# Decoder layer on 8 cores: early own-row columns spread over key and value tiles, q turned in its result's bank, compression products in one bank

### What is the reference?

```python
h = rms_norm(x, attn_norm_g[layer])
(q_n, kc_n, vc_n, ks_n, vs_n, kw_n, vw_n, g_n,
 q_f, k_f, v_f, f_l, m_a, m_b) = jnp.split(h @ w_in[layer], offsets, axis=-1)
y_nsa = nsa_attention(...)   # compress_tokens: gelu(flat @ w1) @ w2, for keys and for values
y_fox = fox_attention(...)
merged = sigmoid(m_a) * (y_nsa @ w_branch_nsa) + sigmoid(m_b) * (y_fox @ w_branch_fox)
x = x + merged @ w_out
u, v = jnp.split(rms_norm(x, ffn_norm_g) @ w_up, 2, axis=-1)
x = x + (gelu(causal_dwconv(u)) * v) @ w_down
return rms_norm(x, final_norm_g)
```

### Which lines change?

The early own halves (88) are spread evenly behind the eight key halves and the 24 value halves after the front, so 2 or 3 each. q is transposed back into the bank of its own result (6 or 7) instead of bank 4, and that bank is handed on after the copy of the transposed q. Both compression products go to bank 4, each at its own columns, instead of taking turns in banks 6 and 7. The first value half waits for the compression's second GELU (`c1_ok`) in place of the last q.

```diff
-keys_ = sum(half_[0] == "key" for half_ in kv_halves_) - 1
-vals_ = sum(half_[0] == "val" for half_ in kv_halves_)
-Q_HALVES = 32
+wide_ = sum(half_[0] != "cmp" for half_ in kv_halves_)
 for half_ in kv_halves_:
     HALVES.append(half_)
-    if half_[0] == "key" and n_ < keys_:
-        HALVES += own_halves_[n_ * Q_HALVES // keys_:(n_ + 1) * Q_HALVES // keys_]
+    if half_[0] != "cmp":
+        HALVES += own_halves_[n_ * len(own_halves_) // wide_:(n_ + 1) * len(own_halves_) // wide_]
         n_ += 1
-    if half_[0] == "val":
-        more_ = own_halves_[Q_HALVES:]
-        HALVES += more_[m_ * len(more_) // vals_:(m_ + 1) * len(more_) // vals_]
-        m_ += 1
...
+    def cmp_result(i):
+        return pb[CMP_BANK][:, P * (i // 2):P * (i // 2) + 2 * GROUPS * N_CMP]
+    def bank_free(engine, r):
+        if 2 <= r < 6:
+            engine.wait_ge(q_kept, r - 1)
+        elif r >= 6:
+            engine.wait_ge(res_kept, r - 1)
...
         def own_half(n, j, half):
-                if r >= 2:
-                    pe.wait_ge(res_kept, r - 1)
+                bank_free(pe, r)
...
         def cmp_half(n, i, half):
-            if half == 0 and i % 2 == 0:
+            if half == 0 and i == 0:
                 pe.wait_ge(key_kept, 4)
-                pe.wait_ge(res_kept, r - 1)
+                pe.wait_ge(r_ok, 1)
...
         def val_half(n, i, half):
             if i == 0 and half == 0:
-                pe.wait_ge(q_kept, 4)
-                pe.wait_ge(logf_ok, 1)
+                pe.wait_ge(after_ok, 1)
+                pe.wait_ge(c1_ok, 2)
                 pe.wait_ge(key_kept, FRONT)
...
                 if n in TURN_Q:
-                    pe.wait_ge(res_kept, RES_OF["own", 4 * g + 3] + 1)
+                    pe.wait_ge(res_kept, g + 1)
-                    if g >= 1:
-                        pe.wait_ge(q_kept, g)
+                    bank = res_bank(4 * g + 3)[1]
                     for c in range(4):
-                        last = nc.tensor.transpose(pb[Q_BANK][:, c * Q:c * Q + Q], ...)
+                        last = nc.tensor.transpose(bank[:, c * Q:c * Q + Q], ...)
```

More of the change, by code:

```diff
@@ L73 @@
 kv_halves_, own_halves_ = both(KV_ORDER[FRONT:]), both(("own", j_) for j_ in range(EARLY_OWN))
-keys_ = sum(half_[0] == "key" for half_ in kv_halves_) - 1
-vals_ = sum(half_[0] == "val" for half_ in kv_halves_)
-Q_HALVES = 32
-n_, m_ = 0, 0
+wide_ = sum(half_[0] != "cmp" for half_ in kv_halves_)
+n_ = 0
 for half_ in kv_halves_:
     HALVES.append(half_)
-    if half_[0] == "key" and n_ < keys_:
-        HALVES += own_halves_[n_ * Q_HALVES // keys_:(n_ + 1) * Q_HALVES // keys_]
+    if half_[0] != "cmp":
+        HALVES += own_halves_[n_ * len(own_halves_) // wide_:(n_ + 1) * len(own_halves_) // wide_]
         n_ += 1
-    if half_[0] == "val":
-        more_ = own_halves_[Q_HALVES:]
-        HALVES += more_[m_ * len(more_) // vals_:(m_ + 1) * len(more_) // vals_]
-        m_ += 1
 EARLY_END = len(HALVES)
@@ L96 @@
 N_KV = len(HALVES) - N_RAW
-RESULTS = [(k_, i_) for k_, i_, h_ in HALVES if h_ == 1 and ((k_ == "own" and i_ % 4 == 3) or (k_ == "cmp" and i_ % 2 == 1))]
+RESULTS = [(k_, i_) for k_, i_, h_ in HALVES if h_ == 1 and k_ == "own" and i_ % 4 == 3]
 RES_OF = {r_: n_ for n_, r_ in enumerate(RESULTS)}
@@ L264, in build @@
     pb = [ctx.enter_context(nc.psum_tensor(f"bank{b}", [P, 512], F32)) for b in range(8)]
-    KEY_BANKS, VAL_BANKS, RES_BANKS = (0, 1), (2, 3, 4, 5), (6, 7)
+    KEY_BANKS, VAL_BANKS, RES_BANKS, CMP_BANK = (0, 1), (2, 3, 4, 5), (6, 7), 4
     SCORE_BANKS, PT_BANK, PV_BANK = (2, 3), 4, 5
     OUT_BANKS = DOWN_BANKS = (2, 3, 6, 7)
-    U_BANK, V_BANK, TURN_BANKS, Q_BANK = 0, 1, (4, 5), 4
+    U_BANK, V_BANK, TURN_BANKS = 0, 1, (4, 5)
     r_dram = nc.dram_tensor("r_dram", [HEADS, R_LEN], F32, kind="Internal")
@@ L296, in build @@
         sem(n) for n in ("ws_hi_ok", "ws_ok", "fl_ps", "fl_ok", "fz_ok", "fe_ok", "lf_ps", "logf_ok"))
-    ones_ok, cmp_ps, cmp_ok, pad_ok = sem("ones_ok"), sem("cmp_ps"), sem("cmp_ok"), sem("pad_ok")
+    ones_ok, c1_ok, cmp_ps, cmp_ok, pad_ok = (sem(n) for n in ("ones_ok", "c1_ok", "cmp_ps", "cmp_ok", "pad_ok"))
     score_done, logit_ok, max_ok, exp_done, p_ok = (
@@ L320, in ring2_slot, with res_bank @@
         return n % RING2, 16 * (n // RING2 + 1)
-    def res_bank(kind, i):
-        r = RES_OF["own", i | 3] if kind == "own" else RES_OF["cmp", i | 1]
+    def res_bank(i):
+        r = RES_OF["own", i | 3]
         return r, pb[RES_BANKS[r % 2]]
+    def cmp_result(i):
[5 more added lines that the diff above has]
+            engine.wait_ge(res_kept, r - 1)
     def key_bank(i):
@@ L385, in own_half @@
         def own_half(n, j, half):
-            r, bank = res_bank("own", j)
+            r, bank = res_bank(j)
             if half == 0 and j % 4 == 0:
                 pe.wait_ge(ho_ok, 1)
-                if r >= 2:
-                    pe.wait_ge(res_kept, r - 1)
+                bank_free(pe, r)
             pe.wait_ge(kv_lo, ORD[n] + 1)
@@ L394, in cmp_half @@
         def cmp_half(n, i, half):
-            r, bank = res_bank("cmp", i)
-            if half == 0 and i % 2 == 0:
+            if half == 0 and i == 0:
                 pe.wait_ge(key_kept, 4)
-                pe.wait_ge(res_kept, r - 1)
+                pe.wait_ge(r_ok, 1)
             slot, loaded = ring1_slot(n)
@@ L405, in cmp_half @@
                 tok = cmp_tok[:, :, part, :].rearrange("p g (c j) -> p g c j", j=CMP_STRIDE)
-                last = mm(bank[:, 0:2 * GROUPS * N_CMP].rearrange("p (g c) -> p g c", g=2 * GROUPS), ring1[slot][:, k * P:k * P + P],
+                last = mm(cmp_result(i).rearrange("p (g c) -> p g c", g=2 * GROUPS), ring1[slot][:, k * P:k * P + P],
                           tok[:, :, part:part + N_CMP, j], start=part == 0 and j == 0, stop=part == 1 and j == CMP_STRIDE - 1)
@@ L456, in run @@
                     g = TURN_Q[n]
-                    pe.wait_ge(res_kept, RES_OF["own", 4 * g + 3] + 1)
+                    pe.wait_ge(res_kept, g + 1)
                     if g == 0:
                         pe.wait_ge(ident_in, 32)
-                    if g >= 1:
-                        pe.wait_ge(q_kept, g)
+                    bank = res_bank(4 * g + 3)[1]
                     for c in range(4):
-                        last = nc.tensor.transpose(pb[Q_BANK][:, c * Q:c * Q + Q], q_tok[0:Q, c * P:c * P + P], ident[0:Q, 0:Q])
+                        last = nc.tensor.transpose(bank[:, c * Q:c * Q + Q], q_tok[0:Q, c * P:c * P + P], ident[0:Q, 0:Q])
                     last.then_inc(tq_done, 1)
@@ L527, in _ @@
         run(AFTER_AT, EARLY_END)
-        pe.wait_ge(res_kept, RES_OF["cmp", 3] + 1)
+        pe.wait_ge(c1_ok, 2)
         pe.wait_ge(w2_in, 32)
@@ L755, in take @@
                 act.wait_ge(kv_used, ORD[n] + 1)
-                g, src = i // 4, res_bank(kind, i)[1]
+                g, src = i // 4, res_bank(i)[1]
                 if g < 4:
@@ L764, in take @@
                 act.wait_ge(raw_used, ORD[n] + 1)
-                A(g_cmp[:, i // 2, :], res_bank(kind, i)[1][:, (i // 2) * GROUPS * N_CMP:(i // 2 + 1) * GROUPS * N_CMP], ACT.Gelu_apprx_tanh).then_inc(res_kept, 1)
+                A(g_cmp[:, i // 2, :], cmp_result(i)[:, (i // 2) * GROUPS * N_CMP:(i // 2 + 1) * GROUPS * N_CMP], ACT.Gelu_apprx_tanh).then_inc(c1_ok, 1)
             elif kind == "val" and i % 4 == 3:
@@ L782, in run @@
                     act.wait_ge(tq_done, g + 1)
-                    A(q_t[:, 4 * g:4 * g + 4, :].rearrange("p h q -> p (h q)"), pb[Q_BANK][:, 0:4 * Q], ACT.Copy).then_inc(q_kept, 1)
+                    A(q_t[:, 4 * g:4 * g + 4, :].rearrange("p h q -> p (h q)"), res_bank(4 * g + 3)[1][:, 0:4 * Q], ACT.Copy).then_inc(q_kept, 1)
         run(0, 1)
```

### What does the profiler show before the change?

The page is one execution under the profiler, slowest core; times in us unless marked ns, Lnnn a source line. Parts: engine busy times, 40 slices in busy tenths (PEclk is TensorE's granted clock), DMA queues, the critical chain, the costliest instruction groups (busy, mean ns, idle before and its releaser), DMA issues.

```text
span 1124.6 us, 12355 instructions; the slowest of 8 cores (1112.1 to 1124.6 us)
## 1 busy us (share of the span) xinstructions
PE 1042.3 (93%) x4644; PEld 687.3 (61%) x4644; DVE 716.0 (64%) x976; ACT 606.0 (54%) x760; POOL 15.9 (1%) x33
## 2 busy tenths in 40 slices
PE   4889899799999999999997999789999999999995
PEld 3666667576676676777774665455555555555553
DVE  3563433344444444444465998789989888888886
ACT  3733343234343434333244777787777667766774
POOL 1100000000000000000000000000000000000000
PEclk9999999999999999999997999899999999999998
DMA  8924556457666666222229999999999999999992
GB/s 263 276 97 142 184 166 208 155 180 194 189 191 195 179 197 198 72 85 66 78 97 313 339 344 336 346 346 335 344 337 344 338 341 344 338 337 348 336 352 104
DMA packets 50470, 270.78 MB, mean 241 GB/s; under 512 B 6272, under 2 KB 6528, under 8 KB 28201
## 3 DMA queue, kind: packets, MB, share of 16 engines
q1 hardware_dynamic: 46976, 256.40, 69.1%
q10 hardware_dynamic: 1805, 9.68, 2.7%
q0 software_dynamic: 1632, 3.94, 1.4%
HBM read 269.43 MB, written 0.56 MB: 240 GB/s over the span
## 4 chain that ended last, share of the span: by engine, by line
PE 47%; DMA 26%; DVE 17%; ACT 7%; issue 2%; ACTq 0%; DVEq 0%; SPq 0%
DMA ring<-in_w_up_v 11%; PE bank L373 10%; PE bank L374 10%; DVE w_lo L1146 10%; PE bank L375 10%; DMA ring<-in_w_own 4%; PE bank L443 3%; PE bank L444 3%; PE bank L445 3%; DMA ring<-in_w_val 3%; DVE w_lo L977 3%; DMA x<-in_x_all 2%; ACT w_hi L749 2%; DMA ring<-in_w_up_u 2%; PE bank L406 2%
## 5 line engine op out<-in xcount | busy, mean ns | idle before, releaser
L1146 DVE TENSOR_TENSOR w_lo<-ring,w_hi 128x1024 fp32r<-128x1024 f32 x328 | 383.0, 1219 | 58.2 <-ACT w_hi L860 57.1
L860 ACT ACTIVATE w_hi<-ring 128x1024 fp32r<-128x1024 f32 x328 | 331.3, 1053 | 72.7 <-DMA ring<-in_w_up_v 21.6
L977 DVE TENSOR_TENSOR w_lo<-ring,w_hi 128x1024 fp32r<-128x1024 f32 x152 | 185.1, 1224 | 203.6 <-ACT w_hi L749 202.9
L749 ACT ACTIVATE w_hi<-ring 128x1024 fp32r<-128x1024 f32 x152 | 159.7, 1057 | 214.4 <-PE bank L445 76.0
L373 PE MATMUL bank<-w_hi,ho_hi 128*66 128x512 f32 (+1 forms) x608 | 243.6, 401 | 10.5 <-DVE w_lo L977 5.7
L374 PE MATMUL bank<-w_lo,ho_hi 128*66 128x512 f32 (+1 forms) x608 | 240.2, 395 | 0.0
L375 PE MATMUL bank<-w_hi,ho_lo 128*66 128x512 f32 (+1 forms) x608 | 239.8, 394 | 0.0
L373 PE MATMUL bank<-h_hi,w_hi 128*128 128x512 f32 x256 | 115.9, 453 | 27.6 <-DVE h_lo L972 15.8
L373 PEld LDWEIGHTS bank<-w_hi,ho_hi 128*66 128x66 f32 (+1 forms) x608 | 83.0, 137 | 74.2 <-DVE w_lo L977 11.4
L375 PEld LDWEIGHTS bank<-w_hi,ho_lo 128*66 128x66 f32 (+1 forms) x608 | 83.1, 137 | 58.5 <-issue 1.0
L374 PEld LDWEIGHTS bank<-w_lo,ho_hi 128*66 128x66 f32 (+1 forms) x608 | 83.1, 137 | 53.9 <-issue 1.7
(11 more groups left out here) (200 smaller groups left out, 843.6 us busy)
## 6 DMA issues: line engine op xcount, KB each, us to landing
ring<-in_w_own SPq DMA_DIRECT2D x96, 512.0 KB, 5.0
ring<-in_w_up_u SPq DMA_DIRECT2D x44, 1024.0 KB, 26.8
ring<-in_w_up_v SPq DMA_DIRECT2D x44, 1024.0 KB, 25.3
ring<-in_w_down SPq DMA_DIRECT2D x44, 1024.0 KB, 25.8
ring<-in_w_key SPq DMA_DIRECT2D x32, 512.0 KB, 4.9
ring<-in_w_out SPq DMA_DIRECT2D x16, 1024.0 KB, 22.1
ring<-in_w_val SPq DMA_DIRECT2D x24, 512.0 KB, 5.2
ring<-in_w_bra SPq DMA_DIRECT2D x8, 1024.0 KB, 20.0
```

Of the source, the lines that this page charges most:

```text
L749: A(w_hi[b][:], ring1[slot][:], ACT.Copy).then_inc(kv_hi, 1)
L860: A(w_hi[b][:], ring2[slot][:, HALF * (n % 2):HALF * (n % 2) + HALF], ACT.Copy).then_inc(late_hi, 1)
L977: V.tensor_tensor(w_lo[b][:], ring1[ring1_slot(n)[0]][:], w_hi[b][:].bitcast(F32), ALU.subtract).then_inc(kv_lo, 1)
L1146: V.tensor_tensor(w_lo[n % SPLIT2][:], ring2[slot][:, HALF * (n % 2):HALF * (n % 2) + HALF], w_hi[n % SPLIT2][:].bitcast(F32), ALU.subtrac ...
```

### How fast was the old version?

| what | value |
|---|---|
| median of 3 runs | 1126.59 us (1125.26 to 1201.01) |
| the profiled execution | 1126.63 us, span 1124.6 us |
| spans of the 8 cores | 1112.1 to 1124.6 us |
| TensorE, matmuls | 1042.3 us busy, 93% |
| VectorE / ScalarE | 64% / 54% |
| granted TensorE clock, mean of a core | 0.976 to 0.983 |
| chain that ended last | PE 47%, DMA 26%, DVE 17%, ACT 7% |

### What did the forecast say?

The prediction took TensorE as busiest from 85 to 445 us, with only its waits to win: 6.5 - 6 + 0.3 = 1 us net, some 3 more, about 4 us won. It forecast 1122 us, range 1114 to 1130.

### Did it help?

Change in run time: -0.59%.

The changed kernel takes 1123.97 us (median of 20 runs, 1120.23 to 1199.64) where the kernel before took 1132.1 us in the same series (20 runs, 1125.26 to 1217.47). The ratio is 0.9941, 95% interval 0.992 to 0.9963: 0.6% less, about 6.7 us (4.2 to 9.0 by the interval). The medians of both contain disturbed runs, so only the ratio is used here. In the profiled execution the slowest core's span is 1119.9 us (1124.6 before).

What follows compares the result with a forecast made beforehand.

Steps and rivals of the forecast that it cites:

- The key part: Waits for own and key halves' low parts, 10.5 us in nine waits, were to fall to 4, so 6.5 us won.
- held tiles: Ring tiles kept by the compression; with six gaps of three own halves they were to leave 4 us of waits.
- The value part's price: Behind value halves, gaps with three own halves go from 8 to 18; at 0.6 us each 10.8 us, 6 more.
- The ring's pace: Load ring in a stretch with waits: 207 GB/s, 2.5 us for a half of 512 KB.
- The allowance of 3 us for gaps that overlap less badly and for fewer dips of the clock: Some 3 us more won beyond the net 1 us; the clock had been 0.83 in 220 to 230 us.
- The first value half's wait: TensorE's wait before the value halves: 2 of 2.3 us remain, as the GELU stands behind the same split in ScalarE's order.
- That an earlier end of these stages reaches the end: What is won from 85 to 445 us should reach the end, since attention and weight stream only start earlier.
- The slower side: Every three-own gap costs 1.2 us: 21.6 us against 4.8, less 6.8 won, about 1137 us; chance of slower 0.02.

### Why was the prediction right, and where a step of it failed?

The forecast was 1122 us, about 4 us won, with the gain in the key part and a price in the value part. The ratio of 0.9941 is some 6.7 us won (4.2 to 9.0). The direction and the place of the gain held. Two terms of the sum were too large, the key part's gain and the value part's price, and a guess of 3 us was added; that the total still came near is in part luck.

The main cause is the order. Before, each of the first seven key halves was followed by 4 or 5 own halves, and such a stretch asks more of the three-tile ring than TensorE's time covers (14 us of loads against 11.9 us of matmuls, an estimate from 2.5 us a load); the change takes ten own halves out of the key part and puts them behind value halves, where the loads fit beside the matmuls. From the traces of all cores, TensorE's waits in the key part (from the first own half to the first value half) fell from 9.6 to 5.4 us, and those in the value part (from there to the compression's second product) rose only from 3.4 to 4.3; both parts together became 4.6 us shorter. With the new banks and the old order the ratio was 0.9992 (0.9958 to 1.0026) and the key part's waits 9.7 us, so the banks show no gain alone. They are what lets q be finished among the value halves. How many own halves stand in the key part is not all of it: with the new banks and 32 there as before, but only two behind each key half that follows a pair of compression halves, both parts were 3.1 us shorter than before and the key part's waits 1.6 us less (ratio 0.9976, 0.9942 to 1.001).

**The key part: right in kind, too large.** The prediction set 2.5 us per half for the ring against 5.5 us of TensorE for a key half and 1.4 for an own half, and expected 10.5 us of waits for low parts to fall to 4, so 6.5 us won. The 10.5 us are of core 5 and hold one wait of the value part, 0.8 us. In the key part of that core the waits for low parts went from 9.7 to 5.5 us, and in the mean of the cores all of the key part's waits went from 9.6 to 5.4: 4.2 us won by either. That the waits are for the landings is shown by loading only half the columns of the key part's own halves in the kernel before: the median landing of these halves went from 4.6 to 3.2 us and the key part's waits from 9.6 to 5.9, with splits and matmuls unchanged. Most of the 5.4 us left goes when the compression's weights, which keep ring tiles while they are used, get two tiles of their own: the changed kernel then waited 1.1 us in the key part. The prediction had named these held tiles among what would remain.

**The value part's price: wrong.** The prediction divided 4.8 us by eight waits, saw that eight gaps had three own halves, and charged 0.6 us to each of the 18 gaps of the new order, 6 us more. The two eights are different ones. In the trace before, four of the eight waits stand behind gaps of two own halves. Its timeline at 292 to 297 us shows one (start, duration, instruction, and in brackets the idle time and its releaser): the value half's last matmul, twelve own matmuls, that is two halves, and then the wait.

```profile
292.74 0.40 PE L445 MATMUL bank<-w_hi,h_lo 128*128 128x512 f32 x1
292.97 0.39 PE L373 MATMUL bank<-w_hi,ho_hi 128*66 128x512 f32 x1
...
295.53 0.39 PE L375 MATMUL bank<-w_hi,ho_lo 128*66 128x512 f32 x1
296.80 0.47 PE L443 MATMUL bank<-w_hi,h_hi 128*128 128x512 f32 x1 [0.87 <-DVE w_lo L977]
```

It falls where a group of value chunks has ended and ScalarE and VectorE copy its four banks between their splits. The longest of the eight, 1.2 us at 343 us, also stands behind two own halves; the value half that it waited for took 7.5 us from issue to landing, where the median of the page is 5.2. The waits behind gaps of two sum to 3.1 us, those behind gaps of three to 1.7 us, which is 0.2 us for each of eight. After the change, 18 gaps of three came with 4.3 us of waits in the value part (mean of the cores), 0.9 us more than before and not 6; on core 5, which the price was read from, they fell from 5.6 to 3.6 us. With three own halves behind all 24 value halves there were 5.4 us, where 0.6 us a gap would be 14.4.

The prediction's own arithmetic had pointed there: 2.75 own halves gave 9.4 us for TensorE and 9.4 for the ring, and three give 9.7 and 10. That is 0.3 us a gap and not 0.6, an estimate of 5.4 us for 18 gaps. The ring's pace in it held: in the value part it moved 203 GB/s after the change, and 208 GB/s with 72 own halves there, where the prediction went by 207.

**The allowance of 3 us for gaps that overlap less badly and for fewer dips of the clock** was a guess. Its first half stands for what the price got wrong: the waits alone won 4.2 - 0.9 = 3.3 us in the mean of the cores, where the sum without the allowance had 1. Its second half can be read from the traces. On core 5, the one that the prediction read, the mean granted clock of both parts rose from 0.986 to 0.995, worth an estimated 3.4 us (length times the missing share: 5.1 and 1.7 us). In the mean of the cores it rose from 0.990 to 0.992 only, by the same working 0.4 us. So the guess fits the core that it was made for, which had been 9 us behind the others in these parts, and not the mean.

**The first value half's wait: right.** Most of it was to remain, in another form, since the GELU stands where the copy of q stood in ScalarE's order. As a mean of the cores it was 1.6 us before and is 2.0 us now (2.3 and 1.6 on core 5). With the compression's halves in tiles of their own it was 0.5 and 0.4 us in the two orders, so this wait is mostly another cost of the held tiles.

**That an earlier end of these stages reaches the end: right in part.** The value part ends 5.0 us earlier in the mean of the cores, the first branch product starts 4.3 us earlier, and the mean span is 3.3 us shorter (1117.9 to 1114.6) in the profiled execution. With the half loads both parts ended 3.7 us earlier; the ratio of 0.9986 (0.9954 to 1.0017) does not tell that gain from none, and the weight stream at the end took 3.9 us longer. With 72 own halves in the value part both parts were 3.1 us shorter than after the change, and the ratio (0.9955) was no lower. Why the end takes longer in some kernels stays open, and so does why the time fell by more than the 4.6 us of these parts, which the interval of 4.2 to 9.0 us includes.

**The slower side**, every gap of three at 1.2 us, did not come: no value half of the changed kernel's core 5 waited more than 0.8 us for its low part.

A cost that the prediction named only in passing is as large as the change in the length of the two parts. Each pair of compression halves keeps two of the three ring tiles while TensorE uses them, one for about 3.4 us and one for 6.8 us. With those halves in tiles of their own both parts shorten by 4.7 us in the old order (ratio 0.9966, 0.994 to 0.9992) and by 6.1 us in the new one (ratio 0.9954, 0.9909 to 0.9999; the change alone has 0.9941, so the times do not show that second gain). By the traces the order wins 4.6 us with the held tiles and 6.0 us without, so the two add up; neither is the other's cause. Some 1.3 us of the change's 4.6 us are not in the listed waits; the clock accounts for an estimated 0.4 us of them, and the rest stays open.

### What carries over to other kernels?

Where small tiles of work share a load ring with large ones, compare for each stretch the ring's time for all its loads with the matmul time that covers them, and move the short ones to where the ring has time to spare. Before a wait gets a price per gap, look at what stands in front of each single wait in the timeline, and at more than one core: two counts that agree are not a cause, and the core read here was the one that waited most. And operands that are used straight from a load ring, without a copy, hold its tiles for as long as they are used; two tiles of their own shortened the two parts here by as much as the reordering did, 4.7 against 4.6 us.

### What did the runs show of the hardware?

Halving a load on the sync engine's queue from 512 to 256 KB took its median landing, over all cores and the 32 own halves of the key part, from 4.6 to 3.2 us, with eight cores loading at once: 1.4 us for 256 KB, and so by an estimate 2.8 of the 4.6 us for the bytes. The Trainium skill, in "DMA: Bandwidth & Descriptors", section "Anatomy of one DMA — SWDGE (gpsimd) path", fits about 2.0 us and the bytes over 436 GB/s for a load issued on another path; by that the halving would save an estimated 0.6 us. The measured 1.4 us decides here: under this load the size weighs more than the fixed part.

After a wait of TensorE of 2.3 us on core 5 of the kernel before, the granted clock was 0.83 of full speed over the 10 us around it, the lower of its two levels for a part of them, while 240 to 290 us, with a single wait of 0.8 us, ran at 1.00. Not every such wait is followed by a dip: the changed kernel's key part, with a wait of 2.5 us in it, ran at 1.00.
